# Layer 1 of a two-layer decoder on one core: the norm, the turn and the merges of queries and keys placed at other halves of the projection

## The diff under test

In steps of a head group: for queries, `norm_b` and the words come one step later, the two merges one and two steps later, the scaling by the gain three steps later, and the DMA stands one chunk (two halves) later in the queue of SyncE. For keys `norm_a` comes one step earlier; `norm_b` and the words stay. So `norm_a` and `norm_b` are two steps apart where they were one. No instruction is added or taken away.

```diff
                 if g < CG - 1:
-                    if t in (9, 19):
+                    if t in (9, 18):
                         norm_a(q_nat if t == 9 else k_nat)
-                    if t in (10, 20):
-                        norm_b(q_nat if t == 10 else k_nat)
-                    if t in (11, 21):
-                        nat_words(q_nat if t == 11 else k_nat)
-                    if t in (14, 15):
-                        e.nat_merge(qT, t - 14, 4 * (g + 1))
-                    if t == 17:
+                    if t in (11, 20):
+                        norm_b(q_nat if t == 11 else k_nat)
+                    if t in (12, 21):
+                        nat_words(q_nat if t == 12 else k_nat)
+                    if t in (15, 17):
+                        e.nat_merge(qT, t // 17, 4 * (g + 1))
+                    if t == 20:
                         e.nat_scale()
                     if t == 23:
                         e.nat_merge(kT, 0, 4 * (g + 1))
...
             for g in range(CG):
-                turns = {9: turn_nat}
+                turns = {10: turn_nat}
```

## What the kernel has to compute

```python
h = rmsnorm(x, attn_norm[i])
...
    proj = h @ odd_w_in[j]                       # 2048 x 6144
    qc, kc, vc = jnp.split(proj, 3, axis=-1)
    qc = rmsnorm(qc.reshape(b, s, C_HEADS, HEAD_DIM), odd_q_norm[j])   # 32 heads of 64
    kc = rmsnorm(kc.reshape(b, s, C_HEADS, HEAD_DIM), odd_k_norm[j])
    vc = vc.reshape(b, s, C_HEADS, HEAD_DIM)
    mixed = dilated_mixture(qc, kc, vc, slopes_c) @ odd_w_out[j]
x = x + mixed
h = rmsnorm(x, ffn_norm[i])
x = x + swiglu(h, ffn_w_gate[i], ffn_w_up[i], ffn_w_down[i])
```

## The kernel as it stood

| | |
|---|---|
| measured, median of 3 | 2173.14 us |
| profiled execution, its own time | 2173.24 us |
| its span in the trace | 2171.4 us |
| PE busy | 2160.9 us (100%), granted clock 1.00 |
| DVE, ACT, POOL busy | 1244.7 (57%), 1071.6 (49%), 49.1 us (2%) |
| PE busy in 1190 to 1215, 1240 to 1265, 1265 to 1290, 1315 to 1340, 1340 to 1365 us (25 us each) | 23.55, 24.85, 23.26, 24.83, 23.55 us |
| the other 25 us stretches from 1040 to 1465 us | 25.00 us each |
| a half on PE: 12 matmuls that start 0.23 us apart | about 2.7 us |

### Its profile

The page is one execution under the profiler, slowest core; times in us unless marked ns, Lnnn a source line. Parts: engine busy times, 40 slices in busy tenths (PEclk is TensorE's granted clock), DMA queues, the critical chain, the costliest instruction groups (busy, mean ns, idle before and its releaser), DMA issues.

```text
span 2171.4 us, 27671 instructions
## 1 busy us (share of the span) xinstructions
PE 2160.9 (100%) x10061; PEld 1783.2 (82%) x10061; DVE 1244.7 (57%) x1615; ACT 1071.6 (49%) x1440; POOL 49.1 (2%) x29
## 2 busy tenths in 40 slices
PE   9999999999999999999999999999999999999999
PEld 8877888888888888888888777888888888888887
DVE  5764556555555555555667677765555555555555
ACT  6676446434443444444557576654444444344443
POOL 1100000000000000000010101000000000000000
PEclk9999999999999999999999999999999999999999
DMA  8784445666666665555567777756666666755553
GB/s 278 208 246 134 166 151 181 203 211 204 203 203 208 207 203 203 193 193 193 170 218 224 218 224 237 218 187 200 206 199 213 203 204 201 213 204 193 193 193 136
DMA packets 276388, 436.76 MB, mean 201 GB/s; under 512 B 109184, under 2 KB 111968, under 8 KB 265568
## 3 DMA queue, kind: packets, MB, share of 16 engines
q1 hardware_dynamic: 228032, 424.25, 59.6%
q10 hardware_dynamic: 47968, 11.58, 2.8%
q0 software_dynamic: 320, 0.02, 0.0%
HBM read 408.54 MB, written 2.10 MB: 189 GB/s over the span
## 4 chain that ended last, share of the span: by engine, by line
PE 93%; DVE 3%; ACT 2%; issue 1%; POOL 1%; DMA 0%; ACTq 0%; DVEq 0%
PE acc L1269 26%; PE acc L1271 26%; PE acc L1270 26%; PE work L1270 4%; PE work L1269 4%; PE work L1271 4%; PE work L1369 1%; DVE w_lo L1024 1%; POOL hrstd L811 1%; PE work L1403 1%; PE work L1317 1%; ACT p_buf L964 1%; ACT w_hi L831 1%; PE work L1378 0%; DVE s_buf L1119 0%
## 5 line engine op out<-in xcount | busy, mean ns | idle before, releaser
L831 ACT ACTIVATE w_hi<-raw 128x1024 fp32r<-128x1024 f32 x756 | 794.6, 1059 | 845.0 <-PE acc L1271 842.7
L1024 DVE TENSOR_TENSOR w_lo<-raw,w_hi 128x1024 fp32r<-128x1024 f32 x756 | 916.0, 1222 | 496.7 <-ACT w_hi L831 496.1
L1269 PE MATMUL acc<-w_hi,xT_hi 128*128 128x512 f32 (+1 forms) x2080 | 810.4, 390 | 5.5 <-DVE w_lo L1024 5.3
L1271 PE MATMUL acc<-w_hi,xT_lo 128*128 128x512 f32 (+1 forms) x2080 | 806.2, 388 | 0.0
L1270 PE MATMUL acc<-w_lo,xT_hi 128*128 128x512 f32 (+1 forms) x2080 | 806.0, 388 | 0.0
L1269 PEld LDWEIGHTS acc<-w_hi,xT_hi 128*128 128x128 f32 x2080 | 390.5, 188 | 89.3 <-DVE w_lo L1024 7.8
L1271 PEld LDWEIGHTS acc<-w_hi,xT_lo 128*128 128x128 f32 x2080 | 390.5, 188 | 80.6
L1270 PEld LDWEIGHTS acc<-w_lo,xT_hi 128*128 128x128 f32 x2080 | 390.6, 188 | 78.7
L1269 PE MATMUL work<-w_hi,stage_hi 128*128 128x512 f32 x352 | 137.0, 389 | 0.0
L1271 PE MATMUL work<-w_hi,stage_lo 128*128 128x512 f32 x352 | 136.9, 389 | 0.0
L1271 PE MATMUL acc<-w_hi,stage_lo 128*128 128x512 f32 x352 | 136.9, 389 | 0.0
(11 more groups left out here) (113 smaller groups left out, 1188.3 us busy)
## 6 DMA issues: line engine op xcount, KB each, us to landing
raw<-in_ffn_w_gate_dram SPq DMA_DIRECT2D x88, 1024.0 KB, 5.1
raw<-in_ffn_w_up_dram SPq DMA_DIRECT2D x88, 1024.0 KB, 5.1
raw<-in_ffn_w_down_dram SPq DMA_DIRECT2D x88, 1024.0 KB, 4.8
raw<-in_odd_w_in_dram SPq DMA_DIRECT2D x48, 1024.0 KB, 5.8
raw<-in_even_w_in_dram SPq DMA_DIRECT2D x33, 1024.0 KB, 5.7
raw<-in_even_w_out_dram SPq DMA_DIRECT2D x16, 1024.0 KB, 5.0
raw<-in_odd_w_out_dram SPq DMA_DIRECT2D x16, 1024.0 KB, 7.0
bias<-in_bias_dram SPq DMA_DIRECT2D x24, 384.0 KB, 3.9
```

Of the source, the lines that this page charges most:

```text
L831: act.activation(w_hi[:, s, :], raw[:, r // 2, (r % 2) * HALF:(r % 2 + 1) * HALF], ACT.Copy).then_inc(hi_ready, 1)
L1024: dve.tensor_tensor(w_lo[:, s, :], raw[:, r // 2, (r % 2) * HALF:(r % 2 + 1) * HALF], w_hi[:, s, :].bitcast(F32), ALU.subtract).then_inc(l ...
L1269: pe.matmul(out_ps, x_hi, wh, start=start, stop=False)
L1271: return pe.matmul(out_ps, x_lo, wh, start=False, stop=stop)
```

## On the chip

Change in run time: -0.26%.

In nine runs of each on the same chip the kernel after takes 2166.94 us (median, 2166.75 to 2167.9) and the kernel before 2172.44 us (2172.17 to 2173.3): ratio 0.9974, 95% interval 0.9966 to 0.9983, so 5.5 us less. The time lies 0.26 us under the predicted range.

A forecast was written before the change was run, and what follows sets the result against it. TensorE was taken to bound the kernel; 3.9 us from three large holes, 0.6 us from small ones and -0.1 us for shifts gave 4.4 to 4.6 us off 2173.1 us: 2168.6 us, range 2167.2 to 2170.4.

The forecast's parts named there:

- main mechanism: Keys' norm: a second low part between the norm's two steps fills VectorE's 2.80 us idle wait for the 3.81 us power.
- three large holes: TensorE behind the keys' norm, waiting for a low part: about 1.6 us each, 1.3 us each gained after the refill.
- two small ones: TensorE holes of about 0.15 us at the queries' norm, which should close; with their refill 0.6 us gained.
- What comes back: Keys' low part made behind the squares and sums: a new hole of up to 0.8 us, 0.3 us taken as left.
- The wait it named: VectorE's 0.53 us wait for the scores, as the queries' first merge (1.41 us of ScalarE) leaves the step ahead.
- The price of a hole: Large hole: 1.46 us in the trace, about 1.6 us with the slower first matmul, 0.50 us instead of 0.39.
- The turn of the keys: TensorE's wait for the turned keys, 0.3 us once, may grow by 0.2 us; with other shifts -0.1 us.
- The way to a slower kernel: Merges and scaling beside later scores make ScalarE's high parts over 2 us late per group: about 2175 us; slower 0.02.

## Looking back

### Why the prediction was right in its main mechanism and fell short in size

**The main cause.** By the starts of its matmuls, which in a steady stream come every 0.2266 us, TensorE lost 6.54 us in layer 1's attention before the change, nearly all because VectorE, which works in order, sat idle 2.8 us for a 3.81 us power on GpSimd between the two steps of a head norm, and only then made the low part of the weights that TensorE was waiting for. With the power replaced by a 1.13 us addition and no step moved, the same stretch took 6.53 us less by the trace. The change cut the loss to 1.02 us without making anything faster: a second low part is made during the power, and VectorE reaches the keys' norm 0.6 us earlier. The kernel went from 2172.44 to 2166.94 us. By the traces the 5.53 us are made up of 2.87 us from the sums of the keys, made one step earlier, 1.84 us more from ScalarE's merges and scaling of the queries, moved to later steps, and 0.82 us more from the queries' own scaling (`norm_b`), words and DMA, moved one step later.

**Where the gain lies: right.** The prediction put three large holes in TensorE's stream, one in each of three head groups, behind the keys' norm, and two small ones behind the queries' norm. In the trace after, all five are closed. With only the keys' sums moved a step earlier the kernel was 3.1 us faster and had no large hole left; with only what belongs to the queries moved, the two small ones closed.

**What comes back: right in place, in size partly by luck.** It said that the low part made behind the sums would be late by up to 0.8 us, and that 0.3 us of it would stay, because a merge of the queries leaves ScalarE ahead of the scores, for which VectorE waited 0.53 us. With only the keys' sums moved a step earlier, TensorE started that half 0.75 us late, and the hole cost 0.9 us. With the merges and the scaling of the queries moved as well, it started 0.17 us late or less and the hole cost 0.3 us, and that kernel was 1.6 us faster (2169.72 to 2168.1 us). So 0.6 us was undone, not 0.5, and the slower starts behind the hole, which the prediction left out, brought 0.15 us back: two small errors that cancel.

The wait it named was not the one that went. In the kernel before, VectorE waited twice on ScalarE ahead of the keys' norm: 0.77 us for a high part that ScalarE had made behind its two merges of the queries, and then the 0.53 us for the scores. These are VectorE's rows before, and then after:

```profile
1184.61 1.23 DVE L1024 TENSOR_TENSOR w_lo<-raw,w_hi 128x1024 fp32r<-128x1024 f32 x1 [0.77 <-ACT w_hi L831]
```

```profile
1182.91 1.22 DVE L1024 TENSOR_TENSOR w_lo<-raw,w_hi 128x1024 fp32r<-128x1024 f32 x1
...
1184.94 0.18 DVE L1138 RECIPROCAL rden<-den 128x4 f32<-128x4 f32 x1 [0.81 <-ACT p_buf L964]
```

The wait for the high part is gone and that for the scores has grown to 0.81 us; still, counted from the row norm at the attention's start, VectorE gets to this reciprocal of the softmax 0.6 us earlier. It is so in all three groups, and in each run that moved the merges. The merges are no side matter: with all that belongs to the queries moved and the keys' sums left in place, VectorE's work also began 0.6 us earlier, and each large hole went from 1.75 to 1.15 us.

**The price of a hole: too small, the first missed step.** It took 1.6 us for a large hole and 0.3 us for a small one. Measured to the eleventh matmul behind the hole they cost 1.75 and 0.47 us. The trace showed 1.46 us idle, and the prediction added 0.11 us for the first matmul (0.50 us instead of 0.39). But the last matmul ahead of a hole counts as busy 0.16 us past the moment at which its follower is due, and those behind the hole start 0.33 and 0.24 us apart instead of 0.23. In all a hole costs 0.3 us more than its idle time. Over three large holes and two small ones the prediction was short by 3 x 0.15 + 2 x 0.17 = 0.8 us.

The Trainium skill ("TensorE: Matmul & The Clock Gate", section "Step-by-step: what each phase is for") says that the drain of one matmul overlaps the fill of the next in a stream, and that an isolated one can't hide it. The trace agrees in kind: a matmul is shown for 0.39 us in a stream of starts 0.2266 us apart, and for 0.50 us behind each hole.

**The turn of the keys: wrong in sign, the second missed step.** It feared that TensorE, now earlier, would wait 0.2 us longer for the turned keys. That cost fell from 0.35 to 0.03 us. These are TensorE's rows at the scores of that group before, and then after:

```profile
1282.73 0.83 PE L1369 MATMUL work<-t_two,v_nat 128*64 128x128 f32 x12
1283.84 1.58 PE L1403 MATMUL work<-kT,qT 64*128 64x256 f32 x16 [0.28 <-ACT kT L869]
```

```profile
1278.59 0.82 PE L1369 MATMUL work<-t_two,v_nat 128*64 128x128 f32 x12
1279.38 1.58 PE L1403 MATMUL work<-kT,qT 64*128 64x256 f32 x16
```

In the group where TensorE had waited, the words of the keys were made at 1273.50 us and the product ahead of the scores began at 1282.02, 8.52 us later; after, at 1269.05 and 1277.88, 8.83 us later. In the old order TensorE stood waiting for the low part that VectorE makes just ahead of those words, so the words came late against TensorE. Taking that wait away gave the words the lead of 0.31 us by which the two stretches differ. Making the keys' sums one step earlier does this alone: with it the scores began 0.79 us after the product before them, and with only what belongs to the queries moved still 1.08 us.

**The sum.** Forecast: 3 x 1.3 + 0.6 - 0.1 = 4.4 us. Measured by the trace: 3 x (1.75 - 0.33) + 2 x 0.47 + 0.32 = 5.5 us. The two missed steps, the price of a hole (0.8 us) and the turn of the keys (0.4 us), less 0.1 us for new holes of 0.33 instead of 0.3 us, make up the difference of 1.1 us. The time itself missed by more, 2166.94 against 2168.6 us, since the forecast was taken off 2173.1 us, the median of three runs, and nine runs gave 2172.44 us. Off 2173.1 us a gain of 5.5 us would have ended at 2167.6 us, inside the forecast's 2167.2 to 2170.4 us; it took the misjudged steps and the lower start together to land under it. The way to a slower kernel that it named, a ScalarE late with its high parts, did not show: the trace after has no wait of TensorE for a high part between 1040 and 1420 us, the 0.99 us left there stand behind a low part of VectorE, and ScalarE's high part ahead of the keys' norm came earlier.

### What to carry to other kernels

Where an engine that feeds the bottleneck works in order, put more of its own deliveries between the hand-over to a slow engine and the use of the answer. Here 3.81 us of power stood against 1.14 us from one low part to the next; two instead of one closed the large holes, with 1.64 us of waiting left. A third was not tried. Then look at the delivery that was moved behind the hand-over: it is the next to be late (0.9 us here), and the remedy may lie on a third engine: moving ScalarE's two merges one and two steps later, and its scaling three, took 0.6 us of it away. Price a hole in a stream of matmuls by the starts ahead of and behind it, not by the idle time shown.

### What the runs showed of the hardware

- The power on GpSimd took 3.81 us for 128 x 16 elements and 0.70 us for 128 x 2; an addition of the same 128 x 16 operands took 1.13 us. The time goes by the operation and the size, not by the hand-over alone.
- Full windows can hide holes. After the change every one of the seventeen 25 us windows from 1040 to 1465 us reads 25.00 us busy for TensorE, while three holes in them cost 0.99 us together. The Trainium skill ("Perfetto Trace Analysis", section "Identifying the Most-Contended Engine") calls TensorE's busy share no good measure of how close a kernel is to its limit, because pipelined matmuls look smaller in the trace. The trace agrees on the measure, with these 0.99 us, but not on the direction: a matmul is shown for 0.39 us where the next starts after 0.23 us, so it looks larger, and that covers the holes.
- The start of layer 1's attention varied by 0.8 us between traces (ScalarE's wait for the gains, at the start of the program, took 4.9 us in one and 4.0 us in another), nearly as much as the two small holes cost together (0.94 us). Differences within a stage, between two fixed events, are free of it.
